# Spare identity products, a halved first weight unit and later small weights in a hybrid decoder trunk

**Profile.** How to read it: one execution, slowest core, us unless ns; L and a number is a source line. 1 busy time by engine, 2 the same in 40 slices (tenths; PEclk the granted TensorE clock), 3 DMA queues, 4 the chain that set the end, 5 groups by cost and what they waited for, 6 DMA issues and landing times.

```text
span 1522.1 us, 21367 instructions
## 1 busy us (share of the span) xinstructions
PE 1486.7 (98%) x7838; PEld 1270.1 (83%) x7838; DVE 1107.0 (73%) x1016; ACT 918.7 (60%) x930; POOL 35.6 (2%) x49
## 2 busy tenths in 40 slices
PE   6999999999999999999889999999999999999997
PEld 5998888799998998888768888888888888888886
DVE  4575664655446666656698988888888898988997
ACT  5544434643346544335567777777777787877774
POOL 0000000000000000000010000000000000000100
PEclk9999999999999999999799999999999999999998
DMA  7543546566665434445799999999999999999991
GB/s 277 179 154 146 218 183 228 181 221 213 221 205 197 166 139 189 191 166 189 282 365 403 385 392 361 403 365 391 371 368 410 366 395 375 374 398 361 405 380 52
DMA packets 62088, 428.67 MB, mean 282 GB/s; under 512 B 6928, under 2 KB 6928, under 8 KB 12752
## 3 DMA queue, kind: packets, MB, share of 16 engines
q1 hardware_dynamic: 55872, 405.08, 70.2%
q0 software_dynamic: 5872, 21.76, 3.5%
q10 hardware_dynamic: 288, 1.05, 0.2%
HBM read 413.71 MB, written 14.16 MB: 281 GB/s over the span
## 4 chain that ended last, share of the span: by engine, by line
PE 94%; DVE 3%; ACT 1%; issue 1%; DMA 1%; SPq 0%; DVEq 0%; ACTq 0%
PE bank L1440 91%; DVE w_lo_mix L348 1%; PE bank L1860 1%; ACT w_hi L340 1%; DMA raw<-stream 1%; DVE w_lo_moe L348 1%; PE bank L1814 0%; PE bank L1531 0%; ACT h_hi L505 0%; PE bank L1618 0%; PE bank L1477 0%; DVE route L866 0%; ACT merged L536 0%; DVE xs L866 0%; DVE moe_rows L866 0%
## 5 line engine op out<-in xcount | busy, mean ns | idle before, releaser
L348 DVE TENSOR_TENSOR w_lo_mix<-raw,w_hi 128x2048 fp32r<-128x2048 f32 (+1 forms) x288 | 599.6, 2107 | 214.3 <-ACT w_hi L340 214.2
L340 ACT ACTIVATE w_hi<-raw 128x2048 fp32r<-128x2048 f32 (+1 forms) x409 | 725.7, 1811 | 2.2 <-DMA raw<-stream 1.2
L1440 PE MATMUL bank<-w_hi,pair_hi 128*128 128x512 f32 x920 | 367.7, 400 | 0.0
L1440 PE MATMUL bank<-w_hi,pair_lo 128*128 128x512 f32 x920 | 359.8, 391 | 0.0
L348 DVE TENSOR_TENSOR w_lo_moe<-raw,w_hi 128x2048 fp32r<-128x2048 f32 x120 | 271.4, 2283 | 0.0
L1440 PE MATMUL bank<-w_lo_mix,pair_hi 128*128 128x512 f32 x604 | 235.8, 390 | 0.0
L1440 PE MATMUL bank<-h_hi,w_hi 128*128 128x256 f32 x736 | 209.6, 285 | 1.3 <-DVE w_lo_mix L348 1.3
L1440 PE MATMUL bank<-h_lo,w_hi 128*128 128x256 f32 x736 | 208.2, 283 | 0.0
L1440 PE MATMUL bank<-h_hi,w_lo_mix 128*128 128x256 f32 x736 | 208.2, 283 | 0.0
L1440 PEld LDWEIGHTS bank<-w_hi,pair_lo 128*128 128x128 f32 x920 | 173.0, 188 | 37.1
L1440 PEld LDWEIGHTS bank<-w_hi,pair_hi 128*128 128x128 f32 x920 | 173.2, 188 | 32.7 <-issue 0.2
(11 more groups left out here) (172 smaller groups left out, 1333.9 us busy)
## 6 DMA issues: line engine op xcount, KB each, us to landing
raw<-stream SPq DMA_DIRECT2D x385, 1024.0 KB, 5.7
slot_rows<-slot_buf POOLq DMA_DIRECT2D x14, 512.0 KB, 6.9
slot_buf<-slot_rows POOLq DMA_DIRECT2D x7, 512.0 KB, 8.5
y_rows<-merged POOLq DMA_DIRECT2D x7, 512.0 KB, 6.5
weights_small<-layer_weights POOLq DMA_DIRECT2D x2, 768.0 KB, 7.2
xs<-x SPq DMA_DIRECT2D x2, 512.0 KB, 7.1
weights_small<-gains POOLq DMA_DIRECT2D x2, 512.0 KB, 4.8
out<-merged ACTq DMA_DIRECT2D x2, 512.0 KB, 3.2
```

Source lines behind the costliest of these rows:

```text
L340: last = nc.scalar.activation(w_hi[:, start:start + cols.stop - cols.start], raw_of(s)[:, cols], ACT.Copy)
L348: last = nc.vector.tensor_tensor(lo_of(s)[:, cols], raw_of(s)[:, cols], w_hi[:, start:start + cols.stop - cols.start].bitcast(F32), ALU.su ...
L1440: return nc.tensor.matmul(dst, lhs_t, rhs, start=start, stop=stop)
```

**Old kernel.**

- time, median of 3: 1526.86 us
- profiled execution, its own time: 1523.56 us
- its span: 1522.1 us
- mean granted TensorE clock: 0.99
- PE busy: 1486.7 us (98%)
- PEld (weight loads) busy: 1270.1 us (83%)
- DVE busy: 1107.0 us (73%)
- ACT busy: 918.7 us (60%)
- HBM read: 413.71 MB

**Computes.**

```python
def reference(x, ...):                       # x: (1, 256, 1024) float32
    for layer in range(2):
        h = rmsnorm(x, ln_mix_g[layer])
        x = x + hybrid_mixer(h, ...)         # h @ w_in (1024 x 7936), four branches, gates, w_out
        h = rmsnorm(x, ln_ffn_g[layer])
        if layer == 0:
            x = x + swiglu(h, ...)           # 1024 -> 2816 -> 1024
        else:
            x = x + moe_swiglu(h, ...)       # 8 experts, top 2
    return rmsnorm(x, ln_final_g)

def moe_swiglu(h, router_w, router_b, w_gate, w_up, w_down):
    logits = h @ router_w + router_b
    top_val, top_idx = lax.top_k(logits, 2)
    top_w = softmax(top_val)
    combine = sum(one_hot(top_idx, 8) * top_w[..., None], axis=-2)
    y = zeros_like(h)
    for e in range(8):
        y = y + combine[..., e:e + 1] * swiglu(h, w_gate[e], w_up[e], w_down[e])
    return y
```

**Change tried.** In the load queue the first unit is fetched as two halves of 1024 columns, each with a semaphore of its own. GpSimd waits for the high parts of the first two units before it fetches the small weights. ACT and DVE split unit 0 by halves; ACT makes the first high half between the squares and the root of the first normalisation, and the second before it scales the rows. PE gets products of the identity with itself, repeated four times to 128 x 512, that are written to a bank nothing reads at that time: 9 before and 3 after the first turn of x, and in the router one after every second step of the second block's logits (three in all), 7 before the small products that count places, and 5 after them.

```diff
@@ sync: loads
-                sp.dma_start(raw[:, b, :], stream1[source(b)]).then_inc(landed1[b], 16)
+                    sp.dma_start(raw[:, 0, 0:HALF], stream1[source(0), :, 0:HALF]).then_inc(unit0_begun, 16)
+                    sp.dma_start(raw[:, 0, HALF:UNIT], stream1[source(0), :, HALF:UNIT]).then_inc(landed1[0], 16)
+                else:
+                    sp.dma_start(raw[:, b, :], stream1[source(b)]).then_inc(landed1[b], 16)
@@ gpsimd
+            pool.wait_ge(hi_ready, 2)
             pool.dma_start(weights_small[:, :], layer_weights[0]).then_inc(small_loaded, 16)
@@ scalar: mixer
-                norm(2 * layer, 0)
                 if layer == 0:
-                    split_hi(act, 0)
+                    squares(0, 0)
+                    act.wait_ge(unit0_begun, 16)
+                    copy(w_hi[:, 0:HALF], raw[:, 0, 0:HALF]).then_inc(half0_hi_ready, 1)
+                    root(0, 0)
+                    act.wait_ge(landed1[0], 16)
+                    copy(w_hi[:, HALF:UNIT], raw[:, 0, HALF:UNIT]).then_inc(hi_ready, 1)
+                    scaled(0, 0)
+                else:
+                    norm(2 * layer, 0)
                 turned_hi(2 * layer, 0, V_MIX_G + DC * layer)
@@ vector: mixer
-                    if layer == 0:
+                    if layer == 0 and b == 0:
+                        dve.wait_ge(half0_hi_ready, 1)
+                        low(lo_of(0)[:, 0:HALF], raw[:, 0, 0:HALF], w_hi[:, 0:HALF])
+                        dve.wait_ge(hi_ready, 1)
+                        low(lo_of(0)[:, HALF:UNIT], raw[:, 0, HALF:UNIT], w_hi[:, HALF:UNIT]).then_inc(lo_ready, 1)
+                    elif layer == 0:
                         split_lo(dve, b)
@@ tensor
+            def keep_warm(n, spare):
+
+                for _ in range(n):
+                    mm(bank[spare][:, :].rearrange("p (j c) -> p j c", j=4), ident_r[:, :],
+                       ident_r[:, :].unsqueeze(1).to_broadcast([P, 4, P]), True, True)
+
@@ tensor: mixer
                 if layer == 0:
+                    pe.wait_ge(ident_ready, 1)
+                    keep_warm(9, 7)
                     turn_x(0, 0)
+                    keep_warm(3, 7)
                 sv(0)
@@ tensor: router
                         last = mm(bank[b][:, 0:EXPERTS], x_t[b][:, k * P:(k + 1) * P],
                                   vec[:, V_RW + EXPERTS * k:V_RW + EXPERTS * (k + 1)], k == 0, k == DC - 1)
+                        if b and k % 2 and k < DC - 1:
+                            keep_warm(1, 3)
                     last.then_inc(logits_done, 1)
+                keep_warm(7, 3)
 
                 pe.wait_ge(tables_loaded, 16)
                 pe.wait_ge(chosen_ready, 1)
...
                 mm(bank[2][:, 16:24], ones, chosen[1], False, True).then_inc(places_done, 1)
+                keep_warm(5, 3)
```

More of the change, by code:

```diff
@@ L203, in trunk @@
         landed2 = [sem(f"landed2_{i}") for i in range(RAW2)]
+        unit0_begun = sem("unit0_begun")
+        half0_hi_ready = sem("half0_hi_ready")
         hi_ready = sem("hi_ready")
@@ L548, in norm, with scaled @@
                 root(i, b)
+                scaled(i, b)
+            def scaled(i, b):
                 act.wait_ge(rstd_ready, TB * i + b + 1)
```

**Effect.** The kernel needs nearly the same time, 0.24% less.

The changed kernel takes 1522.65 us (median of 10 executions, 1519.34 to 1524.42 us) against 1526.49 us before (10 executions of the same series, 1523.82 to 1528.93 us). The ratio is 0.9976 with a 95% interval of 0.9968 to 0.9984: faster by 0.24%, or about 3.7 us. The profiled execution took 1521.09 us, its span is 1519.6 us (1522.1 us before, 2.5 us more), and its mean granted clock is 0.994.

A forecast was written before the change was run, and what follows sets the result against it. TensorE, busy 98%, was taken to set the end except in two half-clock stretches, before the first mixer and around the router. 1526.9 - 1.2 - 4.2 = 1521.5 us, stated as 1521.8 us; range 1519.5 to 1525.2 us.

The forecast's parts named there:

- the term of the start: Before the first mixer: unit 0 split 2.5 to 3 us sooner, but unit 1's low half moves only about 1.2 us; 1.2 us gained.
- Router, spare products that keep the clock up: Around the router, 735 to 752 us: full clock halves small products (1.1 us) and gather (3.4 us); 4.2 us after a small loss.
- the two waits: TensorE's waits in the router, 2.38 and 1.47 us, which the spare products were to fit if warm.
- DVE then limits until about 790 us and carries the gain on: Behind the router's gather: DVE's split, at 751.00 us before, moves as much as the gathered rows, keeping the router's gain.
- The other side: Start and router: clock falls in idle 4 us, delaying gather 2 us, first mixer losing 2.5 us; 1530 us; slower chance 0.05.

**Why the prediction was right, and which steps were not.**

The main cause, shown: the fifteen spare products in the router keep TensorE at 2.4 GHz from 735 to 752 us, where it ran at 1.2 GHz, and so bring DVE's first split behind the gather 4.39 us closer to the last update of x (21.77 us instead of 26.16 us in the profiled executions). With these products alone the router took 21.76 us and the kernel 1522.14 us (median of 12), about the changed kernel's 1522.65 us and 3.9 us under the 1526.05 us of the kernel before beside it. Three of those twelve executions were slow, at 1530 us, and with them the interval of the ratio is 0.9974 to 1.0002; so the medians and the profile carry this reading, and the ratio does not by itself. With the changed start alone the kernel took 0.9995 of the time before (0.9986 to 1.0004): no gain clear of noise.

The Trainium skill, page "TensorE: Matmul & The Clock Gate", section "Part 1: The HAM clock gate (the "warmup" mystery)", puts it so: "the default state is throttled, and activity releases the throttle." The trace agrees in part: with the spare products the clock reads 1.00 from 734 to 752 us. But in the gather of the kernel before TensorE was busy 2.00 us of every 2.00 us from 744 to 750 us and the clock stayed at 0.50, so being busy, as the profile counts it, did not release it there; the measurement decides.

Point by point:

- **Forecast 1521.8 us, measured 1522.65 us, inside the range of 1519.5 to 1525.2 us and clear of noise in the way forecast.** The total is 0.85 us off while the term of the start alone is 1.46 us off, so part of the closeness is luck.
- **Router, spare products that keep the clock up, forecast 4.2 us: right, 4.39 us.** The small products at half their time (2.28 to 1.25 us) and the gather (6.86 to 3.62 us) came as expected, and the spare products fitted the two waits.
- **Start, forecast 1.2 us gained: wrong, 0.26 us lost.** The step that failed is that a warm clock shortens the first half of the first product and its end merely meets the wait for unit 1, so that the 1.2 us by which that wait ends sooner are all kept. The wait did end 1.28 us sooner. That the clock would fall in it was set down only as a rival. The idle time between the halves grew from 0.51 us to 4.63 us, the clock fell in it, and eight of the twelve products of the second half ran at 0.43 us each; that half took 4.40 us instead of 2.86 us, 1.54 us more. Filling that wait with 16 spare products gave the term back: block 1 started at 24.85 us instead of 26.24 us. Leaving out all spare products and keeping the changed loads did not: there the idle stretch was 2.88 us, the clock fell too, and block 1 started at 26.51 us.
- **"DVE then limits until about 790 us and carries the gain on": right up to the wait, and silent on the clock behind it.** The shift of 4.2 us is still there at the first product behind TensorE's 3.32 us wait in the first expert (780.27 us against 784.43 us). Then 1.63 us are lost against the profile before, because the clock falls behind that wait, which both kernels have. With twelve spare products in it (and others at the start and in the router) the loss was gone: 39.40 us from DVE's split to the gate products of slab 4 instead of 41.01 us. The fall is hardly the change's doing: it came in every profile but the one before in which that wait was left unfilled, also with the router's spare products alone and with the changed loads and no spare product.
- **The other side, that the clock falls anyway, in the idle time of some 4 us between the halves of the first product and before the second spare batch in the router, 1530 us: such times exist, but not by that sum.** With the router's products alone three executions of twelve took 1529.87 to 1530.03 us; none of them has a profile. The nearest one (the run with the start's wait filled, 1528.01 us) shows the clock fall at 733.9 us. That is in no idle stretch: it is amid the second block's logits, before the seven products come. They then take 3.33 us instead of 1.86 us and push the small products and the gather back. The router takes 28.14 us, 2.0 us more than in the kernel before, which is the delay that the forecast gave. But the first mixer loses nothing there, and 3.61 us more go in the first expert, which the forecast had at nothing; that the figure of 1530 us was met is luck. In the changed kernel itself none of ten executions was that slow. Whether its start protects the router, or ten are too few, is not shown.

The second level of the changed kernel itself, 1523.69 to 1524.42 us at a mean clock of 0.991, has no profile. A fall later in the router, as at 742.3 us in the run without the logits' spare products, would fit it, but that was not shown.

The same page of the Trainium skill, section "HAM oscillation — how this bites in real kernels", tells of a kernel in which a wait of TensorE makes it throttle again, so that what follows the wait starts slow. The start's second half, at 0.43 us a product behind 4.63 us of idleness, agrees. The same page of the Trainium skill, section "What's actually happening", says that the number of slow products varies from run to run with the phase of the chip's activity monitor when the kernel starts. The groups of times here, and the same 3.32 us wait with and without a fall, would fit such a cause, but no run here shows it.

**What to carry to other kernels.**

Spare products are worth as much as the slow stretch they keep fast, and they must be running before the clock falls: the seven that came after a fall took 3.33 us instead of 1.86 us, and where they fill a wait nearly to its end they then delay the real work. A faster first half in front of a fixed wait only lengthens the wait, and the longer wait can cost the clock; fill the wait that remains, or leave the first half alone. Look at the spread of the times and at the mean granted clock of each execution, and not at one profile: a change of this kind moves the shares of the levels, and one profile shows only one of them. Before a difference between two profiles is put down to the change, look for it in the profiles of the variants: the fall in the first expert stood in kernels that had none of the router's spare products.

**What the runs showed of the hardware.**

- The same wait of TensorE, 3.32 us in the first expert, left the clock at 1.00 in the profile before and was followed by a fall in all six other profiles that left it unfilled; a shorter one, 2.88 us at the start, was followed by a fall too. The length of a wait did not settle it.
- The clock fell in stretches that a profile calls busy. In the kernel before it fell at about 734.9 us, in these windows:

```profile
733.00:734.00 1.00, 0.88 (x8) 0.64 (x7) 0.93 (x4) 0.60 (x3) 0.00 (x0) 1.00 0.87 360
734.00:735.00 1.00, 1.00 (x10) 1.00 (x10) 0.63 (x4) 0.48 (x3) 0.00 (x0) 0.93 0.98 401
735.00:736.00 1.00, 1.00 (x6) 1.00 (x7) 0.24 (x2) 0.69 (x1) 0.00 (x0) 0.50 0.66 262
```

- There TensorE was turning blocks of 128 columns and forming logits of 8 columns, one behind the other. The gather before the change was 6.86 us of products of 128 columns with PE busy 2.00 us of every 2.00 us from 744 us on, and the clock stayed at 0.50 all through it; it rose in the products of 512 columns behind it, 2.2 us after the first of them (749.58 to 751.82 us).
- With the clock down, five and seven spare products in a row (2.48 and 3.33 us) did not bring it back in the router of the run with the start's wait filled: the clock read 0.50 in every window of 2 us from 734 to 754 us.
- What a fall behind the same wait costs differs: the 24 products from the end of the 3.32 us wait to the next slab took 5.71 us with the clock up, 7.32 us in the changed kernel and 8.51 us in the run with the start's wait filled.
- At the start the clock column is no guide: in the kernel before it reads 1.00 in the window from 15 to 17 us, where products of 512 columns follow each other at 0.43 us, as they do elsewhere at 0.50.
